# Modulation chunks of the second layer: from VectorE's accumulation to TensorE, in the first FFN pass of a two-layer block

## The edit

Chunks 1 to 20 are now multiplied on TensorE as chunk 0 is: eight matmuls of 32 columns of `c_pad` against 256 columns, in four column groups of the array, with two slices summed in each. ScalarE copies the 128 x 256 result to `macc`, one copy without a scale, and two matmuls against `fold` (128 x 2) sum the four groups and keep the two conditions apart, where four against a column of ones stood. In tile j, TensorE now does the columns of chunk j - 1 and the rows of chunk j between the two parts. VectorE's `mod_round` in the first pass is gone; the last three chunks, in the second pass, stay as they were.

```diff
             def mod_columns(c):
-                pe.wait_ge(sem("mod_sum"), c * 16 + 16)
                 for b in range(2):
-                    for x in range(2):
-                        mm = pe.matmul(ps[:, 3, MODW + 2 * b + x:MODW + 2 * b + x + 1], macc[:, x, P * b:P * b + P], ones[:, 0:1],
-                                       start=(b == 0 and x == 0), stop=(b == 1 and x == 1), skip_group_check=True)
-                mm.then_inc(sem("modcol1_ready"), 1)
+                    mm = pe.matmul(ps[:, 3, MODW + 2 * b:MODW + 2 * b + 2], macc[:, P * b:P * b + P], fold[:],
+                                   start=(b == 0), stop=(b == 1), skip_group_check=True)
+                return mm
...
-            def mod_rows():
-                pe.wait_ge(sem("modw1_in"), 16)
+            def mod_rows(c):
+                pe.wait_ge(sem("modw1_in"), c * 16 + 16)
                 for half in range(2):
                     for g in range(4):
                         mm = pe.matmul(ps[32 * g:32 * g + 32, 3, 0:MODW], c_pad[:, 2 * g + half, :], modw1[:, 2 * g + half, :],
                                        start=(half == 0), stop=(half == 1), tile_position=(0, 32 * g), skip_group_check=True)
-                mm.then_inc(sem("modcol1_ready"), 1)
+                return mm
+
+            def mod_round(c):
+                pe.wait_ge(sem("mod_sum"), c * 16)
+                mod_columns(c - 1)
+                mod_rows(c).then_inc(sem("modcol1_ready"), 1)
...
                             pe.wait_ge(sem("a_done"), j + p.n0)
-                            if mod_round_of is not None:
-                                mod_columns(mod_round_of)
+                            if last:
+                                pe.wait_ge(sem("mod_sum"), 16 * (FT - 1))
+                                mod_columns(FT - 2).then_inc(sem("modcol1_ready"), 1)
+                            else:
+                                mod_round(j)
                         for c in range(2):
-                            if part == 1 and c == 1 and mod_round_of is not None:
-                                pe.wait_ge(sem("mod1_done"), mod_round_of + 1)
+                            if part == 1 and c == 1:
+                                pe.wait_ge(sem("mod1_done"), j)
+                                if not last:
+                                    pe.wait_ge(sem("mod_sum"), j * 16 + 16)
...
+            def mod_row(c):
+                act.wait_ge(sem("modcol1_ready"), c + 1)
+                act.activation(macc[:], ps[:, 3, 0:MODW], ACT.Copy).then_inc(sem("mod_sum"), 16)
...
                     if mod_round_of is not None:
+                        if not (isinstance(j, int) and j == FT - 1):
+                            mod_row(mod_round_of + 1)
                         mod_in(mod_round_of)
...
-            def mod_round(c):
-                dve.wait_ge(sem("modw1_in"), c * 16 + 16)
-                dve.wait_ge(sem("modcol1_ready"), c + 1)
-                for k in range(KT):
-                    for x in range(2):
-                        n = 2 * k + x
-                        if k == 0:
-                            ins = dve.tensor_scalar(macc[:, x, :], modw1[:, k, :], c_pad[:, k, x:x + 1], None, ALU.mult)
-                        else:
-                            dve.wait_ge(sem("mod_sum"), c * 16 + (n - 1))
-                            ins = dve.scalar_tensor_tensor(macc[:, x, :], modw1[:, k, :], c_pad[:, k, x:x + 1], macc[:, x, :], ALU.mult, ALU.add)
-                        ins.then_inc(sem("mod_sum"), 1)
...
                     gate(i * 2 + 1, 1)
-                    mod_round(i * 2 + 1)
                     conv(i * 2 + 2, 0)
                     add(i * 2 + 1, 1)
                     gate(i * 2 + 2, 0)
-                    mod_round(i * 2 + 2)
```

More of the change, by code:

```diff
@@ L213, in build @@
         modw1 = at("modw1", WORK + 20480, [P, KT, MODW])
-        macc = at("macc", WORK + 28672, [P, 2, MODW])
+        macc = at("macc", WORK + 28672, [P, MODW])
         macc_x = [at(f"macc_x{i}", SMALL + 8064 + 12288 + 1024 * i, [P, MODW]) for i in range(3)]
@@ L927, in project_first @@
                     half(0, 1, in_second_part).then_inc(sem("g_done"), 1)
-                    mod_rows()
+                    mod_rows(0).then_inc(sem("modcol1_ready"), 1)
                     mod_turn(5)
@@ L932, in project_first, with project_in @@
                     spread("c_pre2", TC)
-                def project_in(j, par, mod_round_of=None):
+                def project_in(j, par, last=False):
                     s = (p.k0 + par) % 2
@@ L971, in ffn @@
                 with pe.Fori(0, FT // 2 - 1) as i:
-                    project_in(i * 2 + 1, 1, i * 2)
+                    project_in(i * 2 + 1, 1)
                     project_out(i * 2, 0)
-                    project_in(i * 2 + 2, 0, i * 2 + 1)
+                    project_in(i * 2 + 2, 0)
                     project_out(i * 2 + 1, 1)
-                project_in(FT - 1, 1, FT - 2)
+                project_in(FT - 1, 1, True)
                 project_out(FT - 2, 0)
@@ L1709, in tile @@
                         hi_out(turn, j + (p.j0 + 2), s)
-                act.wait_ge(sem("modcol1_ready"), 1)
-                for x in range(2):
-                    ins = act.activation(macc[:, x, :], ps[:, 3, 0:MODW], ACT.Copy, scale=fold[:, x:x + 1])
-                ins.then_inc(sem("mod_sum"), 16)
+                mod_row(0)
                 tile(0, 0)
```

## What the kernel has to compute

```python
def _modulation(cond, w, b):
    m = jax.nn.silu(cond) @ w + b          # w: 1024 x 6144, one for each layer
    return jnp.split(m[:, None, :], N_MOD, axis=-1)

def _conv_ffn(h, w_in, conv_w, conv_b, w_out, grid):
    u, g = jnp.split(h @ w_in, 2, axis=-1)
    g = _dwconv_grid(g, conv_w, conv_b, grid)
    return (jax.nn.silu(g) * u) @ w_out    # 1024 tokens x 1024, hidden width 2816
```

## Where the time went without the edit

| | |
|---|---|
| measured, median of 3 (lowest to highest) | 2458.89 us (2456.41 to 2461.95) |
| profiled execution | 2454.94 us |
| its span | 2453.0 us |
| TensorE matmul busy | 2349.1 us (96%) |
| VectorE busy | 1671.3 us (68%) |
| GpSimd busy | 894.6 us (36%) |
| ScalarE busy | 815.2 us (33%) |
| VectorE, line 2372, all passes | 155.5 us in 280 instructions |

### One profiled run, no edit

One profiled execution on the slowest core, in us unless ns is written; L12 is line 12 of the kernel. 1 busy time (PEld: TensorE's weight loads), 2 busy tenths in 40 slices (PEclk: granted clock), 3 DMA queues, 4 the chain that ended last, 5 costly groups with the idle time before them and its releaser, 6 DMA issues.

```text
span 2453.0 us, 35946 instructions
## 1 busy us (share of the span) xinstructions
PE 2349.1 (96%) x13630; PEld 1921.7 (78%) x13630; DVE 1671.3 (68%) x2156; ACT 815.2 (33%) x1187; POOL 894.6 (36%) x448
## 2 busy tenths in 40 slices
PE   7989999999999999999999998889979999999996
PEld 5557777787778778999889997767658888888884
DVE  4477888888888875553454306723757777889986
ACT  3642111111112125563443333333623333333333
POOL 0012122221212125663322005630576666666653
PEclk9999999999999999999999999989989999999998
DMA  8651212221122244653121238811211111111113
GB/s 345 232 198 78 86 44 84 86 86 64 65 86 86 82 175 160 219 180 113 55 75 59 71 108 218 230 52 69 69 44 57 55 51 51 51 60 69 68 43 137
DMA packets 106689, 255.10 MB, mean 104 GB/s; under 512 B 8928, under 2 KB 62816, under 8 KB 92128
## 3 DMA queue, kind: packets, MB, share of 16 engines
q1 hardware_dynamic: 89024, 228.56, 27.0%
q10 hardware_dynamic: 17568, 25.17, 2.8%
HBM read 223.68 MB, written 30.02 MB: 103 GB/s over the span
## 4 chain that ended last, share of the span: by engine, by line
PE 86%; DVE 5%; ACT 3%; DMA 2%; POOL 2%; issue 2%; SPq 0%; ACTq 0%; DVEq 0%; POOLq 0%
PE ps L737 18%; PE ps L739 17%; PE ps L738 17%; PE ps L1371 5%; PE ps L1373 5%; PE ps L1372 5%; PE ps L1123 2%; PE ps L1124 2%; PE ps L1125 2%; PE ps L839 1%; PE ps L1276 1%; PE ps L774 1%; PE ps L872 1%; PE ps L1014 1%; PE ps L790 1%
## 5 line engine op out<-in xcount | busy, mean ns | idle before, releaser
L3014 POOL TENSOR_TENSOR w_lo<-raw,w_hi 128x2048 fp32r<-128x2048 f32 x57 | 266.8, 4681 | 651.7 <-ACT w_hi L1645 291.3
L737 PE MATMUL ps<-hx_hi,w_hi 128*128 128x512 f32 x848 | 338.2, 399 | 2.5 <-ACT mix_out_c L1799 1.0
L739 PE MATMUL ps<-hx_lo,w_hi 128*128 128x512 f32 x848 | 331.3, 391 | 0.0
L738 PE MATMUL ps<-hx_hi,w_lo 128*128 128x512 f32 x848 | 331.2, 391 | 0.0
L2421 DVE TENSOR_TENSOR y_x<-y_x,ps 128x1024 f32<-128x1024 f32 x176 | 214.7, 1221 | 61.4 <-PE ps L739 56.6
L2403 DVE SCALAR_TENSOR_TENSOR acc<-ps,fcv,acc 128x945 f32<-128x945 f32 (+2 forms) x176 | 215.0, 1222 | 37.1 <-ACT acc L1689 16.0
L2926 DVE TENSOR_TENSOR y_x<-y_x,ps 128x512 f32<-128x512 f32 x304 | 206.9, 687 | 40.8 <-PE ps L739 40.8
L2873 DVE SCALAR_TENSOR_TENSOR acc<-ps,fcv,acc 128x945 f32<-128x945 f32 (+2 forms) x176 | 215.0, 1222 | 16.2 <-DVE acc L2873 2.3
L737 PEld LDWEIGHTS ps<-hx_hi,w_hi 128*128 128x128 f32 x848 | 159.8, 188 | 40.1 <-DVE hx_lo L2560 2.5
L739 PEld LDWEIGHTS ps<-hx_lo,w_hi 128*128 128x128 f32 x848 | 159.8, 188 | 34.0
L738 PEld LDWEIGHTS ps<-hx_hi,w_lo 128*128 128x128 f32 x848 | 160.0, 189 | 30.5
(11 more groups left out here) (414 smaller groups left out, 5616.9 us busy)
## 6 DMA issues: line engine op xcount, KB each, us to landing
raw<-in_ffn_w SPq DMA_DIRECT2D x44, 1024.0 KB, 6.6
modw<-in_modw SPq DMA_DIRECT2D x48, 512.0 KB, 7.0
raw<-in_ffn_w SPq DMA_DIRECT2D x44, 512.0 KB, 5.7
f_raw<-in_ffn_w SPq DMA_DIRECT2D x22, 1024.0 KB, 5.1
modw<-in_modw SPq DMA_DIRECT2D x21, 1024.0 KB, 4.8
raw<-in_mlstm_w SPq DMA_DIRECT2D x14, 1024.0 KB, 5.3
fw_raw<-in_ffn_w SPq DMA_DIRECT2D x22, 512.0 KB, 3.7
vch<-v_scr SPq DMA_DIRECT2D x18, 512.0 KB, 4.4
```

Source lines behind the costliest of these rows:

```text
L737: pe.matmul(out, whi, hhi, start=first, stop=False)
L738: pe.matmul(out, wlo, hhi, start=False, stop=False)
L739: return pe.matmul(out, whi, hlo, start=False, stop=last)
L3014: pool.tensor_tensor(w_lo[:, slot, 0:2048], raw[:, slot, 0:2048], w_hi[:, slot, 0:2048].bitcast(F32), ALU.subtract)\
```

## A guess before measuring

TensorE was taken to bound the first FFN pass: 20 times 0.55 us, less 0.45 us in the last tile, is 10.5 us more; less 2 us of waiting, 8.5 us slower, 2467 us, range 2460 to 2473.

## On the chip

Change in run time: +0.47%.

The changed kernel takes 2469.75 us (median of 6 runs, 2468.53 to 2471.11), against 2458.61 us for the kernel before (6 runs, 2456.41 to 2461.95). The ratio is 1.0047, with a 95% interval from 1.0036 to 1.0059, so it is 8.9 to 14.5 us slower.

What follows compares the result with a forecast made beforehand.

Steps and rivals of the forecast that it cites:

- TensorE's wait for the additions to `y_x`: First FFN pass: 28.5 us expected to stay, as TensorE and VectorE hand two PSUM buffers to and fro.
- The strongest way to the other side: The 28.5 us are VectorE's backlog, a third goes with the accumulation: about 2457 us, not slower; no separate chance given.
- The price of the new matmuls: Eight column-tiled matmuls per tile on TensorE, 16 records, priced at 1.00 us from the kernel's one earlier use.
- a round: Modulation work on TensorE up to the next main matmul, once per tile: from 0.91 to 1.46 us.
- the folding product: Two matmuls per tile on TensorE instead of four, four records: about 0.46 us.
- the wait for VectorE's sum: TensorE's weight load waits 5.5 us in 19 waits, partly hidden; 2 us counted against the added cost.
- ScalarE's copy: ScalarE's added copy falls under 5 us of matmuls in the first half of the following part.
- the earlier loads: Next tile's weights, queued behind the modulation chunk, come earlier, but TensorE does not wait for them.

## Afterwards

### Why the prediction was right

The forecast was 2467 us, in a range from 2460 to 2473 us, and slower; the measured time is 2469.75 us, against 2458.61 us before.

**The main cause.** TensorE sets the time of the first FFN pass, and the change gives it eight more matmuls in each of 20 tiles. From the last main matmul before the modulation work to the first behind it there are 1.17 us before the change and 1.66 us after. Twenty times the 0.49 us is 9.8 us, and the pass from the first modulation columns to the last is 10.5 us longer (695.0 to 705.5 us). With the eight matmuls left out of the changed kernel, and its copies, loads and waits kept, the kernel took 2446.58 us, 0.49% less than the kernel before; with the eight matmuls alone added to the kernel before it took 2481.6 us, 0.95% more.

**TensorE was the bound and VectorE was not.** This was read from a stretch in the middle of the pass, where TensorE was busy 199.69 of 200 us and VectorE 173.54 us, and it held. With 14 of VectorE's 16 accumulation instructions left out of each chunk, and nothing else changed, VectorE lost 125 us of busy time and the kernel took 2457.95 us, 0.9998 of before (0.9989 to 1.0008). So an engine that was busy for 87% of the stretch did not share the limit with the one that was busy for over 99%.

**TensorE's wait for the additions to `y_x` stayed.** The prediction said that its 28.5 us come from two PSUM buffers handed to and fro, since VectorE waits for TensorE in the same additions, and not from VectorE's load. It was 29.2 us after the change and 26.7 us with VectorE's load reduced alone, so it does not come from the accumulation. That the two buffers are its cause is argued: no run changed their number. The strongest way to the other side that the prediction named, that a third of this wait would go with the accumulation, did not happen.

**The price of the new matmuls was right.** The kernel before ran them once, for chunk 0, at 1.00 us, from which the prediction took the price, and in the loop they take 1.01 us from their start to the next main matmul's. Taking them away or adding them moves a round by 1.07 us, the difference being the change of form: the folding product is followed after 0.36 us by a full-width matmul, and after 0.42 us by a column-tiled one. The four column groups do work at once: this kernel's full-width matmuls of 256 columns (`hc_hi` against `w_hi` and `w_lo`, from 909 us on) start 0.12 us apart, by which 16 records of 256 columns one behind the other would take about 1.9 us, an estimate, and they took 1.01 us. The Trainium skill, page "TensorEngine Tiling (Array Packing)", section "Tiling Modes", says that tiles run weight loads and matmuls in parallel, and that a change of the tiling mode drains the engine. The first agrees with the 1.01 us for 16 records; the 0.06 us on the way in fit the second, but no run here took a drain apart from the rest.

**The term that was mis-sized is the wait for VectorE's sum.** The prediction set 2 us of its 5.5 us against the cost, beside a round of 0.91 us. That counted it almost twice: the 0.91 us, eight records of 0.114 us, already held most of the wait, since without it the same eight records take 0.81 us to the next main matmul (the kernel with 14 of VectorE's 16 accumulation instructions left out, where the wait is gone). Ahead of the round the first record starts 0.26 us after the main matmul before it, against 0.23 us from one main matmul to the next, so only 0.03 us of the wait are left to be set against the cost, 0.6 us in 20 tiles. A smaller error went the other way: the folding product was priced at 0.46 us and took 0.42 us, so a round grew by 0.52 us and not by 0.55. Without both errors the sum is 20 x 0.49 us = 9.8 us, less 0.6 us in the last tile and with 0.7 us more in the first round; the prediction's was 8.5 us. The measured difference, 8.9 to 14.5 us, holds the first and just misses the second.

**What the folding product gave.** Two matmuls of two columns in place of four of one column shorten a round, with the wait that goes, from 1.17 to 0.59 us, 11.6 us in 20 tiles. They pay for over half of the new matmuls' 21.4 us, which is why the change costs 10 and not 20 us.

**ScalarE's copy and the earlier loads cost nothing that shows.** The copy of 128 x 256 lasts 0.384 us, and in none of the 20 rounds did TensorE wait for it; the one such wait, 0.2 us, is for chunk 0, ahead of the first round. The weights of a later tile come earlier, since they are no longer queued behind VectorE's sum: ScalarE waited 111.7 us for them in the pass before, and this wait is gone from the list after. TensorE had not waited for them. With the copy, the loads and the waits in place and the eight matmuls left out, the kernel was 7.9 to 16.2 us faster than the kernel before.

### What to carry to other kernels

Work that moves off an engine with slack, onto the engine that sets the pace, is to be priced at its full length there, however well it fits that engine: here 125 us of VectorE's time, taken away alone, were worth nothing that could be measured, and 1.07 us a tile of TensorE's were all paid. Price such a move by one interval, from the last main instruction before the inserted work to the first behind it, in both kernels; then the waits at its edge are in it once, and are not subtracted again. Where two engines wait for each other in the same loop, do not expect that reducing the load of one of them elsewhere shortens the waits: here TensorE's stayed at 26.7 to 29.2 us.

### What the runs showed of the hardware that was not expected

The first round of the pass is dearer than the others. TensorE enters it after 4.2 to 4.4 us of idling (it waits for VectorE's product of the first tile) and goes through it at a reduced granted clock. The first round before, in the changed kernel, with the matmuls added to the kernel before, and with 14 of VectorE's 16 accumulation instructions left out of it, in TensorE's timeline:

```profile
191.47 1.21 PE L790 MATMUL ps<-ones,macc 128*128 128x1 f32 x8 [4.16 <-DVE prod L2410]
192.54 0.78 PE L737 MATMUL ps<-hx_hi,w_hi 128*128 128x512 f32 x1
```

```profile
193.00 0.60 PE L788 MATMUL ps<-fold,macc 128*128 128x2 f32 x4 [4.39 <-DVE prod L2409]
193.53 1.80 PE L807 MATMUL ps<-modw,c_pad 128*32 128x256 f32 x16
195.27 0.80 PE L737 MATMUL ps<-hx_hi,w_hi 128*128 128x512 f32 x1
```

```profile
195.01 1.86 PE L790 MATMUL ps<-ones,macc 128*128 128x1 f32 x8 [4.18 <-DVE prod L2415]
196.80 1.93 PE L795 MATMUL ps<-hx_hi,c_pad 128*32 128x256 f32 x16
198.66 0.80 PE L737 MATMUL ps<-hx_hi,w_hi 128*128 128x512 f32 x1
```

```profile
194.17 1.86 PE L790 MATMUL ps<-ones,macc 128*128 128x1 f32 x8 [4.18 <-DVE prod L2404]
195.89 0.77 PE L737 MATMUL ps<-hx_hi,w_hi 128*128 128x512 f32 x1
```

In the changed kernel the 16 records last 1.80 us here, against 1.07 us later in the pass, and the round 2.27 us from start to start, against 1.43 us. With the matmuls added to the kernel before it is 3.65 us, against 1.98 us later. The granted clock of the stretches behind the idle time (the third number from the end of each line, ahead of the DMA share and GB/s), first of the changed kernel, then of the one with the matmuls added, then of the one with 14 of 16 instructions left out:

```profile
193.00:196.90 3.90, 3.90 (x24) 2.44 (x25) 1.97 (x1) 3.90 (x6) 2.37 (x1) 0.59 0.02 4
```

```profile
195.00:199.00 4.00, 3.99 (x25) 2.71 (x26) 2.06 (x1) 3.10 (x4) 2.37 (x1) 0.50 0.02 4
199.00:203.00 4.00, 4.00 (x10) 3.13 (x10) 3.68 (x4) 1.99 (x2) 1.93 (x1) 0.50 0.00 0
```

```profile
194.17:198.10 3.93, 3.93 (x13) 3.52 (x14) 1.99 (x1) 3.93 (x5) 2.37 (x1) 0.50 0.00 0
```

A granted 0.50 is the lower of the engine's two levels, 1.2 GHz, and with the matmuls added it held there for 8 us of nearly unbroken matmuls. The kernel before had 0.61 over its 3.8 us behind the same wait. So the same added work was dearer in the first round than in the others, which is part of why the pass with the added matmuls was 23.9 us longer than before and not 21.4 us. Not all of this can be put down to added work: with the 14 VectorE instructions left out TensorE's first round has the same instructions as in the kernel before, and yet it took 1.72 us where that took 1.07 us, at a granted 0.50, and the pass was 1.0 us longer up to the second round. So the length of the low stretch differs from one execution to another by itself, and one profile of each kernel cannot tell what the added matmuls did to it.
